# The last of eight units of spectral products on GpSimd instead of VectorE, in a diffusion backbone's long convolution

**Profiler page.** The page is one execution under the profiler, slowest core; times in us unless marked ns, Lnnn a source line. Parts: engine busy times, 40 slices in busy tenths (PEclk is TensorE's granted clock), DMA queues, the critical chain, the costliest instruction groups (busy, mean ns, idle before and its releaser), DMA issues. The chain is left out here.

```text
span 2431.9 us, 32091 instructions
## 1 busy us (share of the span) xinstructions
PE 2355.9 (97%) x11960; PEld 1946.8 (80%) x11960; DVE 1367.6 (56%) x2020; ACT 876.3 (36%) x1305; POOL 126.1 (5%) x245
## 2 busy tenths in 40 slices
PE   6999999999999998999999999999999999999997
PEld 2588788899987877888888888888887778888886
DVE  5677833575666565733277743743664688433334
ACT  1443222444544564432132432222354214322222
POOL 1012200000021000000011000200000000000000
PEclk8999999999999998999999999999999999999999
DMA  8578932355552111332377222842322212223222
GB/s 329 204 282 285 345 116 69 128 161 187 167 150 77 44 36 35 98 112 89 109 258 246 101 94 84 304 142 78 113 88 70 104 65 75 98 79 116 89 79 76
DMA packets 97106, 327.06 MB, mean 134 GB/s; under 512 B 12288, under 2 KB 12704, under 8 KB 95200
## 3 DMA queue, kind: packets, MB, share of 16 engines
q1 hardware_dynamic: 67968, 222.27, 26.9%
q0 software_dynamic: 28016, 101.99, 12.2%
q10 hardware_dynamic: 1008, 1.25, 0.1%
HBM read 313.67 MB, written 8.39 MB: 132 GB/s over the span
## 5 line engine op out<-in xcount | busy, mean ns | idle before, releaser
L533 PE MATMUL psum<-h_hi,w_hi 128*128 128x512 f32 (+1 forms) x2256 | 850.2, 377 | 12.7 <-DVE w_lo L1735 6.1
L535 PE MATMUL psum<-h_hi,w_lo 128*128 128x512 f32 (+1 forms) x2256 | 841.9, 373 | 0.0
L534 PE MATMUL psum<-h_lo,w_hi 128*128 128x512 f32 (+1 forms) x2256 | 841.7, 373 | 0.0
L1735 DVE TENSOR_TENSOR w_lo<-raw,w_hi 128x1024 fp32r<-128x1024 f32 (+2 forms) x442 | 470.7, 1100 | 80.7 <-ACT w_hi L1196 78.0
L533 PEld LDWEIGHTS psum<-h_hi,w_hi 128*128 128x128 f32 x2256 | 425.8, 189 | 93.5 <-issue 10.6
L1196 ACT ACTIVATE w_hi<-raw 128x1024 fp32r<-128x1024 f32 (+2 forms) x442 | 406.3, 951 | 236.9 <-PE psum L535 158.7
L535 PEld LDWEIGHTS psum<-h_hi,w_lo 128*128 128x128 f32 x2256 | 425.5, 189 | 75.7
L534 PEld LDWEIGHTS psum<-h_lo,w_hi 128*128 128x128 f32 x2256 | 426.0, 189 | 72.6 <-issue 0.7
L533 PE MATMUL psum<-act_hi,w_hi 128*128 128x512 f32 (+1 forms) x880 | 325.6, 370 | 5.1 <-DVE w_lo L1735 4.0
L534 PE MATMUL psum<-act_lo,w_hi 128*128 128x512 f32 (+1 forms) x880 | 323.7, 368 | 0.0
L535 PE MATMUL psum<-act_hi,w_lo 128*128 128x512 f32 (+1 forms) x880 | 323.7, 368 | 0.0
(11 more groups left out here) (300 smaller groups left out, 1838.7 us busy)
## 6 DMA issues: line engine op xcount, KB each, us to landing
raw<-in_gate_up SPq DMA_DIRECT2D x220, 512.0 KB, 4.2
mod_raw<-in_w_rows POOLq DMA_DIRECT2D x152, 512.0 KB, 5.5
raw<-in_down_a SPq DMA_DIRECT2D x80, 384.0 KB, 3.7
raw<-in_down_b SPq DMA_DIRECT2D x80, 320.0 KB, 3.1
raw<-in_hy_in SPq DMA_DIRECT2D x24, 512.0 KB, 3.5
raw<-in_mix_in SPq DMA_DIRECT2D x22, 512.0 KB, 4.0
mod_raw<-in_w_mod POOLq DMA_DIRECT2D x16, 512.0 KB, 9.1
filt_dram<-made SPq DMA_DIRECT2D x6, 1024.0 KB, 4.3
```

Of the source, the lines that this page charges most:

```text
L533: pe.matmul(out, w_hi[:, slot, c:c + P], hi, start=start, stop=False)
L534: pe.matmul(out, w_hi[:, slot, c:c + P], lo, start=False, stop=False)
L535: return pe.matmul(out, w_lo[:, slot, c:c + P], hi, start=False, stop=stop)
L1735: ins = dve.tensor_tensor(w_lo[:, slot, 0:cols], raw[:, slot, 0:cols], w_hi[:, slot, 0:cols].bitcast(F32), ALU.subtract)
```

**Old kernel.**

| | us |
|---|---|
| median of 3 runs | 2428.26 (2427.69 to 2434.3) |
| the profiled execution | 2433.61 |
| its span, first to last instruction | 2431.9 |
| TensorE busy | 2355.9 |
| VectorE busy | 1367.6 |
| ScalarE busy | 876.3 |
| GpSimd busy | 126.1 |

**Reference program.**

```python
def bidir_fftconv(u, k_f, k_b, bias):
    L = u.shape[1]
    k = jnp.concatenate([k_f, jnp.zeros_like(k_f[:1]), k_b[:0:-1]], 0)
    uf = jnp.fft.rfft(u.astype(F32), n=2 * L, axis=1)
    kf = jnp.fft.rfft(k, n=2 * L, axis=0)
    y = jnp.fft.irfft(uf * kf[None], n=2 * L, axis=1)[:, :L]
    return (y + u.astype(F32) * bias.astype(F32)).astype(u.dtype)

def hyena_mixer(h, w_in, b_in, w_sh, b_sh, f0, fb0, f1, fb1, f2, fb2, f3, freq, bias, w_out):
    L = h.shape[1]
    z = short_conv(h @ w_in + b_in, w_sh, b_sh)
    x0, x1, v = jnp.split(z, 3, axis=-1)
    k_f, k_b = hyena_filter(L, f0, fb0, f1, fb1, f2, fb2, f3, freq)
    y = x0 * bidir_fftconv(v * x1, k_f, k_b, bias)
    return y @ w_out
```

**Change tried.**

`products` is left as it is for units 0 to 6. Unit 7 is made by GpSimd, in a function of its own, `last_unit`, at the end of GpSimd's queue. It uses `prod` for the second sum and `full` as the temporary of both pairs, so it goes one j after the other: product, product, addition, and again. It waits for unit 3 (`yf_ready` 4; its first sum goes where half 0's input spectra were), for the forward transforms and for the two filters. TensorE and SP wait for `pool_unit` where unit 7 is meant.

```diff
--- before.py
+++ after.py
@@ -420,18 +420,24 @@
         u_turned, u_ready, filt_loaded = sem("u_turned"), sem("u_ready"), [[sem(f"filt_loaded{c}{d}") for d in range(3)] for c in range(2)]
         waves_loaded, unit_used = sem("waves_loaded"), sem("unit_used")
         uf_sum, uf_ready, yf_ready = map(sem, ("uf_sum", "uf_ready", "yf_ready"))
+        pool_step, pool_unit = sem("pool_step"), sem("pool_unit")
         back_ready, g_ready, g_hi_ready, g_split = map(sem, ("back_ready", "g_ready", "g_hi_ready", "g_split"))
         osq_ready, osum_ready, orms_ready, oval_ready = map(sem, ("osq_ready", "osum_ready", "orms_ready", "oval_ready"))
 
         second = [spare_lo[:, 2, :], spare_lo[:, 3, :]]
 
+        pool_lag, pool_temp = (v[:].rearrange("p a c -> p (a c)") for v in (prod, full))
+
+        def second_of(unit):
+            return pool_lag if unit == 7 else second[unit % 2]
+
         def products(eng, step_sem, step, c, i, part, t0, t1, done, before):
 
             def flat(v):
                 return v.rearrange("p m c -> p (m c)")
 
             unit = 4 * c + 2 * i + part
-            sums = [flat(y_f[c][:, i, 2 * part:2 * part + 2, :]), second[unit % 2]]
+            sums = [flat(y_f[c][:, i, 2 * part:2 * part + 2, :]), second_of(unit)]
             if before:
                 eng.wait_ge(done, before)
             for j in range(2):
@@ -442,7 +448,7 @@
                 eng.wait_ge(filt_loaded[c][i - j + 1], 16)
                 if j and unit == 5:
                     eng.wait_ge(back_ready, KT // 2)
-                elif j and unit >= 2:
+                elif j and 2 <= unit < 7:
                     eng.wait_ge(unit_used, unit - 1 if unit < 5 else unit - 2)
                 eng.tensor_tensor(sums[j], one[0], one[1], ALU.mult).then_inc(step_sem, 1)
                 eng.tensor_tensor((t0, t1)[j], two[0], two[1], ALU.mult).then_inc(step_sem, 1)
@@ -510,7 +516,8 @@
                 for s in ss:
                     run_stage(s)
             run_stage(hy_in)
-            sp.wait_ge(yf_ready, 8)
+            sp.wait_ge(yf_ready, 7)
+            sp.wait_ge(pool_unit, 1)
             run_stage(hy_out)
             for s in ffns[4]:
                 run_stage(s)
@@ -1136,14 +1143,17 @@
 
                 def back(c, i, part):
                     unit = 4 * c + 2 * i + part
-                    pe.wait_ge(yf_ready, unit + 1)
+                    if unit < 7:
+                        pe.wait_ge(yf_ready, unit + 1)
+                    else:
+                        pe.wait_ge(pool_unit, 1)
                     for t in range(4):
                         out = psum[:, 4 * c + t, i * HB:i * HB + HB]
                         for m in range(2 * part, 2 * part + 2):
                             pe.matmul(out, y_f[c][:, i, m, t * P:t * P + P], idft[:, m, :], start=(m == 0), stop=False)
                         for m in range(2):
                             lo = m * 512 + t * P
-                            ins = pe.matmul(out, second[unit % 2][:, lo:lo + P], idft[:, 2 * part + m, :],
+                            ins = pe.matmul(out, second_of(unit)[:, lo:lo + P], idft[:, 2 * part + m, :],
                                             start=False, stop=(part == 1 and m == 1))
                         if i == 1 and part == 1:
                             ins.then_inc(back_ready, 1)
@@ -2603,7 +2613,6 @@
                     spectra_of(1, i, part)
                 for t in range(4):
                     gate(t)
-                spectra_of(1, *CONV_PARTS[3])
                 split_g(range(4))
                 gate(4)
                 gate(5)
@@ -2643,6 +2652,25 @@
                     for part in range(4):
                         dst, src = slice(32 * part, 32 * part + 32), slice(32 * (part ^ 1), 32 * (part ^ 1) + 32)
                         pool.dma_start(square[dst, r % 2, :], full[src, r % 2, :]).then_inc(swap_landed[r % 2], 16)
+
+            def last_unit():
+
+                def flat(v):
+                    return v.rearrange("p m c -> p (m c)")
+
+                step = 0
+                for j, total in enumerate((flat(y_f[1][:, 1, 2:4, :]), pool_lag)):
+                    f, u = filters[1][2 - j], u_f[1][:, j]
+                    pool.wait_ge(filt_loaded[1][2 - j], 16)
+                    if j:
+                        pool.wait_ge(pool_step, step)
+                    pool.tensor_tensor(total, flat(f[:, 0:2, :]), flat(u[:, 2:4, :]), ALU.mult).then_inc(pool_step, 1)
+                    pool.tensor_tensor(pool_temp, flat(f[:, 2:4, :]), flat(u[:, 0:2, :]), ALU.mult).then_inc(pool_step, 1)
+                    step += 2
+                    pool.wait_ge(pool_step, step)
+                    ins = pool.tensor_tensor(total, total, pool_temp, ALU.add)
+                    ins.then_inc(pool_unit if j else pool_step, 1)
+                    step += 1
 
             load_mods(0, 0, 0, 2, False)
             load_mods(2, 0, 2, 8)
@@ -2682,6 +2710,9 @@
                 for d in (1, 0, 2):
                     pool.wait_ge(filt_stored[d], 32)
                     pool.dma_start(filters[c][d], filt_dram[c][:, d]).then_inc(filt_loaded[c][d], 16)
+            pool.wait_ge(yf_ready, 4)
+            pool.wait_ge(uf_ready, 16)
+            last_unit()
 
     return nc
```

**Outcome.** Change in run time: +0.33%.

| | before, us | after, us |
|---|---|---|
| median of 5 runs each | 2428.61 (2427.69 to 2434.3) | 2440.83 (2437.28 to 2441.75) |
| the profiled execution | 2433.61 | 2437.28 |
| its span | 2431.9 | 2435.5 |

The two medians lie 12.2 us apart (1.0050). The ratio on record for this comparison, which isn't that of the medians, is 1.0033, with a 95% interval of 1.0021 to 1.0045: 8 us slower. The two ratios agree within their intervals, and all of these figures are a loss; its size is known only to some us from the times.

A forecast was written before the change was run, and what follows sets the result against it. TensorE, busy 97% of the span, was taken as the bound, with VectorE's products feeding it at 0.65 us slack. The terms + 12.41 + 2.76 - 7.66 = + 7.5 us on the median 2428.26 gave 2435.8 us, range 2420 to 2440.

The forecast's parts named there:

- no sharing: Rival in units 4 to 6: GpSimd and VectorE share no read path, gain 7.66 us, to 2420.6 us; 18%.
- wait for a gate: Rival: VectorE keeps the read path until a gate's first instruction at 1968.46; + 7.5 us again, 2435.8 us; 12%.
- dear: Rival: GpSimd's three streams run one behind the other, 3.09 us an instruction; shift + 10, 2438.3 us; 10%.
- The fourth: Rival: sharing in part, or quick GpSimd at 1.2 to 2.1 us in all; shift 0 to + 5; 15%.
- step 1: Unit 4 takes in five GpSimd instructions of 2.60 us, 13.0 in all; TensorE starts on it 12.41 us later.
- my forecast case: GpSimd and VectorE alternate instruction by instruction, at 2.2 to 2.7 us each, giving 2434 to 2437 us; 45%.
- my middle between streams: Price of one GpSimd product: middle between two and three streams, (1.95 + 2.93) / 2 = 2.44 us.
- Step 3: GpSimd's sixth instruction falls in unit 5; units 5 and 6, done at 1977.20 and 1984.14, come in time for TensorE.
- step 2: TensorE's unit 4 transform, behind its wait, runs at the slow clock: 9.67 us, 2.76 us lost.
- The gain that stood against it: Removing TensorE's 4.75 us wait before unit 7 and 2.76 us of slow clock behind it: 7.66 us at most.
- "Same" and "slower": Chances of the outcome against the 0.3% (7.3 us) line: no change 0.44, slower 0.44, with faster at 0.12.

The follow-up runs named there:

- The two ratios: The changed kernel against the kernel before, compared twice: ratio 1.0033 (1.0021 to 1.0045), then 1.0025 (1.0013 to 1.0037).
- the twelve runs later: The changed kernel run once more, 12 runs beside 23 of the kernel before: ratio 1.0025 (1.0013 to 1.0037), medians 6.7 us apart.
- the memsets: The kernel before, unit 7 on VectorE, plus six GpSimd memsets of 128x1024 beside unit 4: 2432.38 us in a single run beside 2430.5.
- the copies: The kernel with six added GpSimd memsets, each replaced by a 128x1024 copy reading one operand: 2440.23 us in a single run.
- The first comparison: The changed kernel against the kernel before, five runs each: ratio on record 1.0033 (1.0021 to 1.0045), 8 us slower.
- beside the gates: The changed kernel, but GpSimd's six instructions wait for unit 6 instead of unit 3: ratio 1.0017 (1.0006 to 1.0027) to the kernel before.

**Why the prediction was right.**

**The sign and the mechanism held.** The two engines alternate, instruction by instruction, TensorE waits in one piece before unit 4, the clock is down behind that, and unit 7 follows unit 6 at once. The time was forecast at 7.5 us above before; 8 and 6 us were measured by the two ratios, 6.5 and 6.9 by the stretch. The median of the five runs, 2440.83 us, lies 5 us above the forecast 2435.8 and just past the upper end of the range, 2440; the five runs of either kernel spread over 4 to 7 us, so a median of them is uncertain by some us, and the twelve runs later have their median 6.7 us above that of before. Three rivals are out: VectorE's instructions didn't keep 1.22 us (no sharing), GpSimd didn't have to wait for a gate, and it wasn't dear. The fourth, a price of 1.2 to 2.1 us in all, was missed only narrowly, as the next point shows. The Trainium skill ("SBUF — State Buffer", Who interferes with whom) says that a VectorE instruction with two SBUF inputs contends with a GpSimd instruction that reads SBUF, not with one that only writes: the traces agree on each count, the memsets at 6.93 us for unit 4, the copies at 12.00 us.

**Unit 4 came out at + 13.0 us by two errors that cancel** (step 1). I had five instructions at 2.60 us, since VectorE was to be first. Measured are six at 2.17: GpSimd got ahead of VectorE at the start, so all six fell in unit 4. An instruction holds VectorE for 2.16 us (3.30 - 1.14), below the 2.44 that I took between two and three streams; the 0.16 us for lost overlap and handing over don't show on top. That the sum came out is luck: five instructions at 2.17 us would have made it 10.85 - 0.59 + 2.76 - 7.66 = + 5.4 us (0.59 is what step 1 took off its 13.0 for the slack). The price also lies just under the 2.2 to 2.7 us of my forecast case. The Trainium skill's figure ("GPSIMD Engine Reference", on performance versus the Vector engine), by estimate 2.25 us for 1024 columns, was nearer than my middle between streams: the first instruction's 2.34 us and these 2.16 lie on either side of it.

**Step 3 was right in its end and not in its detail**: nothing fell in unit 5, and units 5 and 6 came in time all the same.

**The clock was mis-sized** (step 2): I put 2.76 us for the transform behind the wait, 9.67 us in all. It took 1973.04 - 1964.45 = 8.59 us, 1.68 more than 6.91. The half clock lasted 3.35 us there and not 5.25, though the wait was longer. The term rested on one row, and the runs scatter: the transform behind a wait took 8.59 and 9.10 us in the two traces of the changed kernel, and up to 9.67 in the others. TensorE's start on unit 4 came 1964.45 - 1944.39 = 20.06 us behind VectorE's, where it was 7.56 us before: 12.50 us later. With the measured terms the sum is 12.50 + 1.68 - 7.66 = 6.52 us, and the stretch says 6.51.

**The gain that stood against it** was as stated, 7.66 us at the most, and the change got it: no wait before unit 7. It was paid for with 14.2 us elsewhere. "Same" and "slower" stood at 0.44 each, since the forecast of 7.5 us lay on the line that I had drawn between them, 0.3% or 7.3 us. The first comparison lies above that line and the second below, and both intervals contain it, so the runs don't decide between the two.

**What to carry to other kernels.**

Moving work to an idle engine can cost more than it frees if the two can't read at the same time: ask what stands beside the moved instructions, and whether it has slack. Here VectorE's stream of two-operand instructions had 0.65 us of it, and six moved instructions cost VectorE 13.0 us, nearly twice the 6.8 us that they had taken on it. Look first whether the wait comes from the order on the busy engine; turning the order and filling the gap won 3 us in the trace without another engine, too little to show in the times, and 6 us, which they do show, once TensorE followed piece by piece.

**What the runs showed of the hardware.**

- What GpSimd holds VectorE by, for 128x1024 in float32: nothing for a memset (0.95 us long), 0.84 us for a copy (1.04 us alone), 2.16 us for a product or addition (2.34 us for a product alone). Two steady streams took turns one to one (3.3 us from start to start on both engines); I had thought it possible that VectorE keeps the path.
- A VectorE instruction that reads PSUM and one full SBUF tensor kept its 0.74 us beside a reading GpSimd; one with both tensors in SBUF went from 0.69 to 2.07 us. No run has a VectorE instruction with a single SBUF tensor and no PSUM beside a reading GpSimd.
- The granted clock behind a wait was 0.50 for 5.25 us after 4.75 us of idle time, 0.51 for 3.35 us after 12.19 us, and 0.50 for about 4.9 us after 5.25 us. The length of the slow piece doesn't follow that of the wait. A transform of 6.91 us at full clock took 9.67 us behind 4.75 us of idle time (the kernel before), 8.69 behind 4.47 (memsets), 9.53 behind 8.41 (beside the gates), and 9.10 behind 12.15 where the same kernel had taken 8.59 behind 12.19. Why is open.
